# Attention pipeline: mask and exponent at a later stage, copies moved to ScalarE, one subtraction moved to GpSimd

### What does this kernel compute?

```python
def _masked_softmax(s, mask):
    s = jnp.where(mask, s.astype(jnp.float32), -jnp.inf)
    m = jnp.max(s, axis=-1, keepdims=True)
    m = jnp.where(jnp.isfinite(m), m, 0.0)
    e = jnp.exp(s - m)
    l = jnp.maximum(jnp.sum(e, axis=-1, keepdims=True), TINY)
    return e / l, (m + jnp.log(l))[..., 0]
...
    s = jnp.einsum('bqgre,bige->bqgri', qg, kc) * SCALE
    p_cmp, _ = _masked_softmax(s, (cmp_last[None, :] <= t[:, None])[:, None, None, :])
    o_cmp = jnp.einsum('bqgri,bige->bqgre', p_cmp.astype(vc.dtype), vc)
```

### What was edited?

The mask moves from stage s to s+1 and the exponent, reciprocal and normalisation from s+1 to s+2; the transpose stays at s+3. The small score product of a sample's new keys moves with the mask. For the compressed unit, the subtraction of the minimum goes from VectorE to GpSimd, which signals ScalarE by a semaphore of its own. All copies of `ksw` and `C`, those of `Q` from the tenth pass on and of the last two `K` loads go to ScalarE; before, every second one did.

```diff
--- before.py
+++ after.py
@@ -889,7 +889,7 @@
 UNITS = [(k, p, j) for p in range(PASSES) for k, j in (ORDER_D if p < HB else ORDER_N)]
 NU = len(UNITS)
 UNIT = {u: n for n, u in enumerate(UNITS)}
-LAG_T, LAG_V = 3, 4
+LAG_M, LAG_E, LAG_T, LAG_V = 1, 2, 3, 4
 STAGES = NU + LAG_V + 2
 PAIR = {"d": "d", "l": "l", "w": "w"}
 
@@ -989,8 +989,9 @@
         chunk[key] = len(chunk)
 
     for s in range(-1, STAGES):
-        if 0 <= s < NU and UNITS[s][0] == "sl":
-            add("new", s)
+        u = s - LAG_M
+        if 0 <= u < NU and UNITS[u][0] == "sl":
+            add("new", u)
         u = s - LAG_T
         if 0 <= u < NU:
             kind = UNITS[u][0]
@@ -1086,7 +1087,7 @@
         ident_made, zeroed, tails = sem("l_ident_made"), sem("l_zeroed"), sem("l_tails")
         q_hi, q_lo, k_hi, k_lo, v_hi, v_lo, c_hi, c_lo = (sem("l_" + x) for x in ("q_hi", "q_lo", "k_hi", "k_lo", "v_hi", "v_lo", "c_hi", "c_lo"))
         sel_ready, dve_c, pool_c = sem("l_sel_ready"), sem("l_dve_c"), sem("l_pool_c")
-        s_min, n_min = sem("l_s_min"), sem("l_n_min")
+        s_min, c_shifted = sem("l_s_min"), sem("l_c_shifted")
         kvc_in, mask_in, ksk_in, ksv_in, kwk_in, kwv_in = (sem("l_" + x) for x in ("kvc_in", "mask_in", "ksk_in", "ksv_in", "kwk_in", "kwv_in"))
         acc_out = [sem(f"l_acc_out{k}") for k in range(2)]
         win_out, oT_out = sem("l_win_out"), sem("l_oT_out")
@@ -1263,9 +1264,14 @@
 
             for s in stages():
                 p, at = pass_at(s)
-                u = unit_at(s, 1)
+                u = unit_at(s, LAG_E)
                 if u is not None:
                     norm(u)
+                u = unit_at(s, LAG_M)
+                if u is not None and UNITS[u][0] == "c":
+                    done(pool, masked, u)
+                    e = e_ring[:, u % E_SLOTS, 0:TILES * NS].rearrange("p (a n) -> p a n", n=NS)
+                    nc.gpsimd.tensor_tensor(e, e, c_min[:].unsqueeze(2).to_broadcast([P, TILES, NS]), ALU.subtract).then_inc(c_shifted, 1)
                 for kind, n in split_at[s]:
                     split(kind, n)
                 if at == 0 and 0 < p < HB:
@@ -1332,7 +1338,6 @@
                     for c in range(0, PAST, 512):
                         last = nc.tensor.matmul(out[0:NS, c:c + 512], b.bd_nsa[:, i, :], ks_T[:, c:c + 512], start=True, stop=True)
                     last.then_inc(s_filled, 1)
-                    nc.tensor.matmul(ring("new", u)[0:NS, 0:NS], b.bd_nsa[:, i, :], b.kn_T[:, 0, :], start=True, stop=True).then_inc(t_filled, 1)
                 else:
                     emptied(pe, ("ksw", p, 2))
                     nc.tensor.matmul(out[0:NS, 0:WIN], b.bd_nsa[:, i, :], kw_T, start=True, stop=True)
@@ -1479,6 +1484,10 @@
                 u = unit_at(s, 0)
                 if u is not None:
                     qk(u)
+                u = unit_at(s, LAG_M)
+                if u is not None and UNITS[u][0] == "sl":
+                    nc.tensor.matmul(ring("new", u)[0:NS, 0:NS], b.bd_nsa[:, sample_of(UNITS[u][1]), :], b.kn_T[:, 0, :],
+                                     start=True, stop=True).then_inc(t_filled, 1)
                 u = unit_at(s, LAG_T)
                 if u is not None:
                     tr(u)
@@ -1490,7 +1499,7 @@
 
         def by_act(e):
 
-            return e[0] in ("Q", "K", "kd", "ksw", "C") and e[-1] % 2 == 1
+            return e[0] in ("ksw", "C") or e[0] == "Q" and e[1] > HB or e[0] == "K" and e[1] > HB + 1 or e[0] in ("Q", "K", "kd") and e[2] % 2 == 1
 
         def copy_out(eng, copy, e):
 
@@ -1589,8 +1598,10 @@
             def exp(u):
                 kind, p, j = UNITS[u]
                 k = u % E_SLOTS
-                done(act, masked, u)
-                if kind == "c":
+                if kind != "c":
+                    done(act, masked, u)
+                else:
+                    act.wait_ge(c_shifted, p - HB + 1)
                     e = e_ring[:, k, 0:TILES * NS]
                     nc.scalar.activation(e, e, ACT.Exp, scale=-1.0).then_inc(exped, 1)
                     return
@@ -1684,8 +1695,7 @@
                     e3 = e.rearrange("p (a n) -> p a n", n=NS)
                     ch.step(nc.vector.tensor_tensor(e, src[:, 0:w], masks[:, M_CMP - SEQ:M_CMP - SEQ + w], ALU.add))
                     ch.step(nc.vector.tensor_reduce(c_min[:], e3, AX, ALU.min))
-                    ch.step(nc.vector.tensor_scalar(c_min[:], c_min[:], CLAMP, None, ALU.min))
-                    nc.vector.tensor_tensor(e3, e3, c_min[:].unsqueeze(2).to_broadcast([P, TILES, NS]), ALU.subtract).then_inc(masked, 1)
+                    nc.vector.tensor_scalar(c_min[:], c_min[:], CLAMP, None, ALU.min).then_inc(masked, 1)
                 elif kind == "sl":
                     r, i = NS, sample_of(p)
                     mask(e_ring[0:r, k, 0:PAST].rearrange("p (b c) -> p b c", c=SLC_BLK), src[0:r, 0:PAST].rearrange("p (b c) -> p b c", c=SLC_BLK),
@@ -1799,10 +1809,10 @@
                     ch.step(nc.vector.tensor_scalar(sel[:, 2, :], blk, selm[:, 1:2], BIG, ALU.is_equal, ALU.mult))
 
             for s in stages():
-                u = unit_at(s, 0)
+                u = unit_at(s, LAG_M)
                 if u is not None:
                     low(u)
-                u = unit_at(s, 1)
+                u = unit_at(s, LAG_E)
                 if u is not None:
                     ratio(u)
                 u = unit_at(s, LAG_T)
```

### Where does the old version spend its time?

The page is one execution under the profiler, slowest core; times in us unless marked ns, Lnnn a source line. Parts: engine busy times, 40 slices in busy tenths (PEclk is TensorE's granted clock), DMA queues, the critical chain, the costliest instruction groups (busy, mean ns, idle before and its releaser), DMA issues. The chain is left out here.

```text
span 2168.8 us, 30299 instructions
## 1 busy us (share of the span) xinstructions
PE 1901.7 (88%) x10694; PEld 1568.2 (72%) x10694; DVE 1131.0 (52%) x2660; ACT 813.9 (38%) x1705; POOL 264.3 (12%) x334
## 2 busy tenths in 40 slices
PE   3998996576888779999893997999999999999997
PEld 3787775466677667777773875888888888888885
DVE  4876861222676667778775332443443444344344
ACT  3444430101777656666664222221222123122211
POOL 0000000111443333344331000000000000000000
PEclk9999997797999999999997998999999999999999
DMA  5322213660555522322225302211211221123012
GB/s 181 103 86 89 80 51 60 105 134 18 133 156 150 137 77 91 99 83 85 82 93 161 113 10 82 97 50 48 97 59 39 97 97 59 39 97 109 31 36 87
DMA packets 171094, 189.96 MB, mean 88 GB/s; under 512 B 54900, under 2 KB 137732, under 8 KB 169748
## 3 DMA queue, kind: packets, MB, share of 16 engines
q1 hardware_dynamic: 170958, 188.17, 29.4%
HBM read 166.60 MB, written 59.81 MB: 104 GB/s over the span
## 5 line engine op out<-in xcount | busy, mean ns | idle before, releaser
L2392 DVE SCALAR_TENSOR_TENSOR m_conv<-m_ext,m_taps,m_conv 128x512 f32<-128x512 f32 x44 | 33.1, 752 | 363.7 <-ACT m_ext L2325 363.7
L1603 ACT ACTIVATE l_e<-l_e,l_nmin 128x640 f32<-128x640 f32 (+11 forms) x224 | 169.3, 756 | 32.5 <-DVE l_nmin L1663 32.4
L2377 DVE TENSOR_TENSOR f_x<-m_pd,f_x 128x512 f32<-128x512 f32 (+1 forms) x198 | 135.3, 688 | 82.3 <-PE m_pd L2266 82.3
L1663 DVE CUSTOM_DVE_ANT_0 l_e<-l_s,k_masks 128x1024 f32<-128x1024 f32 (+3 forms) x192 | 137.9, 718 | 71.6 <-PE l_s L1311 65.7
L1562 ACT ACTIVATE l_pT_hi<-l_t 128x512 fp32r<-128x512 f32 (+3 forms) x288 | 126.8, 469 | 124.4 <-PE l_t L1351 121.5
L2266 PE MATMUL m_pd<-m_wd_hi,m_g_hi 128*128 128x512 f32 (+1 forms) x396 | 158.9, 401 | 8.0 <-DVE m_wd_lo L2412 8.0
L2323 ACT ACTIVATE m_conv<-m_pa,m_taps 128x512 f32<-128x512 f32 x44 | 34.3, 779 | 347.0 <-PE m_pu L2230 347.0
L1738 DVE TENSOR_TENSOR l_pT_lo<-l_t,l_pT_hi 128x512 fp32r<-128x512 f32 (+3 forms) x288 | 143.5, 526 | 31.2 <-ACT l_pT_hi L1562 30.5
L1351 PE MATMUL l_t<-k_ident,l_e 128*128 128x128 f32 x816 | 133.0, 281 | 28.8 <-DVE l_pT_lo L1738 18.9
L2266 PE MATMUL m_pd<-m_wd_lo,m_g_hi 128*128 128x512 f32 (+1 forms) x396 | 157.6, 398 | 0.0
L2266 PE MATMUL m_pd<-m_wd_hi,m_g_lo 128*128 128x512 f32 (+1 forms) x396 | 157.5, 398 | 0.0
(11 more groups left out here) (291 smaller groups left out, 4168.6 us busy)
## 6 DMA issues: line engine op xcount, KB each, us to landing
m_raw<-in_w_gate SPq DMA_DIRECT2D x22, 512.0 KB, 4.7
m_raw<-in_w_up SPq DMA_DIRECT2D x22, 512.0 KB, 6.8
m_raw<-in_w_down SPq DMA_DIRECT2D x11, 1024.0 KB, 5.1
p_raw<-in_w_in SPq DMA_DIRECT2D x5, 2048.0 KB, 7.9
c_rows<-in_cache_cmp SPq DMA_DIRECT2D x64, 128.0 KB
a_kd_k<-in_state_dil SPq DMA_DIRECT2D x8, 1024.0 KB, 8.2
a_kd_v<-in_state_dil SPq DMA_DIRECT2D x8, 1024.0 KB, 7.8
a_kd_k<-in_cache_slc SPq DMA_DIRECT2D x128, 64.0 KB, 1.8
```

Source lines behind the costliest of these rows:

```text
L1603: nc.scalar.activation(e, e, ACT.Exp, bias=nmin[0:r, k:k + 1], scale=-1.0, accum_out=total[0:r, k:k + 1]).then_inc(exped, 1)
L1663: return nc.vector.tensor_tensor_reduce(out=dst, in0=src, in1=m, scale=1.0, scalar=CLAMP, op0=ALU.add, op1=ALU.min, accum_out=low)
L2377: nc.vector.tensor_tensor(xs, pd[d % 3][0:r, :], xs, ALU.add).then_inc(d_added, 1)
```

### What were the times without the change?

| | |
|---|---|
| measured, median of 3 | 2189.08 us |
| profiled execution, own time / span | 2170.7 us / 2168.8 us |
| TensorE busy in the span | 1901.7 us (88%) |
| VectorE / ScalarE / GpSimd busy | 1131.0 / 813.9 / 264.3 us |
| VectorE mask (L1663): busy / idle before it | 137.9 us / 71.6 us, of it 65.7 us for scores |
| ScalarE exponent (L1603): busy / idle before it | 169.3 us / 32.5 us |
| VectorE low part (L1738): busy / idle before it | 143.5 us / 31.2 us |

### What happened to the run time?

Run time went up by 2.4%.

The changed kernel took 2238.86 us (median of 4 runs, 2227.63 to 2245.74) against 2188.99 us before: a ratio of 1.0238, 95% interval 1.0187 to 1.0288. It is slower by about 50 us.

What follows compares the result with a forecast made beforehand. TensorE was taken to set the attention's pace, with about 66 us idle, much of it waiting on VectorE. Recovering 29 us of 58 us of waits, less 2 us for new ones, gave 2162 us, range 2132 to 2195.

Steps and rivals of the forecast that it cites:

- 29 us fewer waits on VectorE: Attention: half of TensorE's 58 us of waits on VectorE's subtraction that frees transpose buffers was taken as recovered, 29 us.
- 2 us of new waits: Attention: charge for mask, exponent and normalisation following each other closely and scores waiting for a later mask, 2 us.
- The idle time of TensorE that the forecast started from: Attention: TensorE idles about 32 us in the dilated passes and 34 us in the sparse ones, about 66 us.
- VectorE would begin a stage with scores already there: Attention: VectorE's 0.81 us mask would run while TensorE computes the next scores, instead of waiting for the running stage's scores.
- The strongest way to the other side: Short stages without value product: transposes wait for GpSimd's normalisation, 0.25 us in 232 stages, 58 us; 2218 us; slower: chance 0.16.
- the forecast of 2.7 us in each of 8 passes: Sparse passes: VectorE sheds three copies of 0.68 us and the compressed subtraction, estimated 0.7 us: 2.7 of some 46.5 us.

### Why was the prediction wrong?

The forecast was 2162 us, a gain of 27 us: 29 us fewer waits on VectorE, less 2 us of new waits. The kernel took 2238.86 us instead of 2188.99. (The idle time of TensorE that the forecast started from, some 66 us, was 82.3 us over the whole attention; the sum doesn't hang on it.)

The main cause is the exponent, put one stage later while the transposes of its result stayed where they were. Exponent, reciprocal and GpSimd's normalisation then had one stage instead of two, and TensorE, the engine that sets the pace, waited for the tiles of probabilities that GpSimd normalises: 46.4 us in 50 waits, where one wait of 5.3 us stood before. With the two later stages alone, copies and subtraction as before, the kernel took 2239.11 us, the whole loss. With the mask back at its old stage and the exponent late, it took 2251.22 us, with 98.6 us of such waits. With the stages of before and the copies and the subtraction moved, it took 2196.36 us, 0.6% over the kernel before.

- That VectorE would begin a stage with scores already there was right: its idle time before the mask went from 71.6 to 3.5 us. That this frees transpose buffers earlier was right as well: TensorE's waits on the subtraction that frees them (the low parts) fell from 58 to 37 us, by 21 us where 29 were forecast.
- The step that failed is the charge of 2 us for the new waits. The prediction saw that mask, exponent and normalisation would have to follow each other closely, but it named only their own durations, 0.81, 0.8 and 0.87 us, and not VectorE's sum and reciprocal between them, nor the work that stands ahead of each in its engine's order. In one compressed unit the exponent started at 928.72 us and ended at 929.35, its sum began on VectorE at 930.15, behind a mask, GpSimd's normalisation at 931.57, and TensorE had then idled for 2.05 us when the tile was done at 932.61. That is 3.89 us from the exponent's start, for 4.06 us in the kernel before, in stages that last 2.4 us on average in the sparse passes (380.43 us over 160 units): two stages held it, one didn't. The new waits were 46.4 us on normalised tiles and 13.6 us of scores on masks: 60 us, not 2.
- A second term was missing: the clock. In the attention TensorE's idle time grew by 24 us, since other waits fell, but its busy time grew by 27 us too, for the same 4292 instructions, with the granted clock down from 0.98 to 0.94. After a wait of 2.05 us the same product took 0.41 us instead of 0.28, at a granted clock of 0.50. When TensorE was given eight spare products to do in each of the eight compressed waits, the clock behind them stayed at 1.00, and TensorE's busy time in the sparse passes, without the spare products, was 353.6 us instead of 361.9. That run took 2229.31 us, too near the changed kernel to say what the clock is worth in time.
- The strongest way to the other side was the one that came: transposes waiting for GpSimd, put at 2218 us. Its waits came out near in sum (58 us against the 46.4 measured), in part by luck: it took 0.25 us in each of 232 stages, and there were 50 waits, of which eight, before the compressed transposes, made 17.2 us. Less the waits it took as won, it had 29 us more idle time, for 24 measured; it came out 21 us short because it had no term for the clock.
- VectorE's lighter load in the sparse passes brought nothing that the runs show. Its busy time fell by 21 us, from 1131.0 to 1109.6, as the forecast of 2.7 us in each of 8 passes had it, but with the stages of before and the load moved the kernel was no faster (2196.36 us, for 2184.77 us of the kernel before on that chip). The subtraction moved to GpSimd takes 1.04 us there for 0.69 on VectorE, and queues behind a normalisation; ScalarE's wait for it grew in that run from 14.0 to 26.3 us.
- The lost distance isn't the only shortage. With transposes and value products a stage later as well, the waits on normalised tiles vanished and the eight dilated passes came to 238.5 us, below the 248.3 of the kernel before. But the sparse passes took 433.7 us (380.4 before), and 427.0 with copies and subtraction put back; there scores waited 41.2 us for the masks that free their two buffers. That those buffers alone hold the sparse passes then is argued from the waits, not shown by a run of its own, and the remaining loss there stays open.

### What carries over to other kernels?

Here, moving one step of a software pipeline later gave its producer more room and took the same stage from its consumer. Count for each pair of steps the stages that lie between them and the work that the engines' orders put there, and compare that with the length of a stage. To move the consumers along as well needs buffers for them: here the dilated passes gained from it (248.3 to 238.5 us) and the sparse ones didn't. A wait on TensorE can be charged twice: in the changed kernel 24 us came as idle time and 27 us as slower work at a lower granted clock, so read the granted clock of the stretch beside its idle time.

### What was unexpected of the hardware?

- The granted clock fell after waits of about 2 us in a stretch that was otherwise busy: 0.66 from 932 to 936 us, behind such a wait, in it 0.50 from 934 to 936 us, and 0.95 over the sparse stretch where it had been 1.00. The fall wasn't certain: it came after all eight such waits in the changed kernel, and after four of eight, of 2.0 to 2.5 us, with the mask alone put back.
- Behind waits that were filled with spare products the clock was 1.00 in all eight passes, and eight transposes took 1.06 us instead of 1.39.
- The time ahead of the attention, with gathers of cached rows that no variant changes, differed by over 20 us between the traced executions, one of each kernel (the attention began at 534.5, 538.7, 555.7 and 558.6 us in four of them). That is nearly half of the effect under study. TensorE's waits for the gathered rows were 26.6 us in the kernel before and 47.8 us in the changed one.
